# The last mixer's sigmoid gates: from three ScalarE operations to one exponential on ScalarE and add, reciprocal and multiply on VectorE

## The edit

ScalarE takes exp(-g) only and then signals VectorE. VectorE adds one in place, takes the reciprocal in place, and multiplies by the gate as before; between its three steps it waits for its own last one.

```diff
-        def sigmoid(g):
-
+        def exp_of(g):
             name, src, part = (("e_gc", t.e_gc), ("e_gd", t.e_gd))[g // 2] + (g % 2,)
             place = t.e_sig[:, 2 * g:2 * g + 2, :]
             act.wait_ge(*sig.emptied(name, part))
-            own.step(act.activation(place, src[:, 2 * part:2 * part + 2, :], ACT.Exp, scale=-1.0))
-            own.after()
-            own.step(act.activation(place, place, ACT.Ln, bias=t.ones[:, 0:1]))
-            own.after()
-            act.activation(place, place, ACT.Exp, scale=-1.0).then_inc(s.silu_tanh, 1)
+            act.activation(place, src[:, 2 * part:2 * part + 2, :], ACT.Exp, scale=-1.0).then_inc(s.silu_tanh, 1)
...
             if i % 2 == 0:
-                sigmoid(i // 2 - 1)
+                exp_of(i // 2 - 1)
...
         def gated(g):
 
             gate, part = (t.e_gc, t.e_gd)[g // 2], slice(2 * (g % 2), 2 * (g % 2) + 2)
+            place = t.e_sig[:, 2 * g:2 * g + 2, :]
             dve.wait_ge(s.silu_tanh, 8 + g + 1)
-            own.step(dve.tensor_tensor(gate[:, part, :], gate[:, part, :], t.e_sig[:, 2 * g:2 * g + 2, :], ALU.mult))
+            own.step(dve.tensor_scalar(place, place, 1.0, None, ALU.add))
+            own.after()
+            own.step(dve.reciprocal(place, place))
+            own.after()
+            own.step(dve.tensor_tensor(gate[:, part, :], gate[:, part, :], place, ALU.mult))
             own.after()
```

## The program it belongs to

```python
def layer_cd(h, w_in, w_out, log_gamma, pos, valid):
    cq, ck, cv, cg, dq, dk, dv, dg = split_cols(h @ w_in, SPLIT_CD)
    oc = retention_chunked(rotary(f(cq, C_HEADS), pos), rotary(f(ck, C_HEADS), pos), f(cv, C_HEADS), log_gamma)
    oc = head_layer_norm(oc).reshape(bsz, P, -1) * jax.nn.silu(cg)
    od = stick_breaking(hd(dq, D_HEADS), hd(dk, D_HEADS), hd(dv, D_HEADS), valid)
    od = od.reshape(bsz, P, -1) * jax.nn.silu(dg)
    return jnp.concatenate([oc, od], axis=-1) @ w_out
```

## Baseline

| what | before |
|---|---|
| time, median of 3 runs | 1197.28 us (1196.71 to 1199.34) |
| profiled execution: its own time | 1197.48 us |
| its span | 1196.2 us |
| PE busy | 1102.9 us (92%) |
| VectorE (DVE) busy | 718.4 us (60%) |
| ScalarE (ACT) busy | 534.1 us (45%) |
| chain that ended last, shares of the span | PE 75%, DVE 13%, ACT 8%, issue 3% |
| TensorE's mean granted clock | 0.949 of full speed |

### Profiler output for the unedited kernel

How to read it: one execution, slowest core, us unless ns; L and a number is a source line. 1 busy time by engine, 2 the same in 40 slices (tenths; PEclk the granted TensorE clock), 3 DMA queues, 4 the chain that set the end, 5 groups by cost and what they waited for, 6 DMA issues and landing times.

```text
span 1196.2 us, 18929 instructions
## 1 busy us (share of the span) xinstructions
PE 1102.9 (92%) x7898; PEld 1013.0 (85%) x7898; DVE 718.4 (60%) x1305; ACT 534.1 (45%) x910; POOL 19.5 (2%) x28
## 2 busy tenths in 40 slices
PE   7998889999998897899899999999999989998886
PEld 7897689999998797557899999989888769797876
DVE  4688567655566746675765555578646746645453
ACT  4444444545453242564454444444325444234542
POOL 0010000000001000000000000000000010000000
PEclk8999899999998987999999999999989979998888
DMA  8424032654552252003245555514323215322101
GB/s 328 177 89 173 22 141 106 234 189 177 209 179 105 75 181 99 1 1 110 99 170 202 196 182 176 176 71 148 112 95 128 94 49 175 107 106 94 50 33 36
DMA packets 22900, 152.27 MB, mean 127 GB/s; under 512 B 2360, under 2 KB 4552, under 8 KB 5152
## 3 DMA queue, kind: packets, MB, share of 16 engines
q1 hardware_dynamic: 20784, 144.71, 33.8%
q10 hardware_dynamic: 1632, 4.64, 1.1%
q0 software_dynamic: 400, 1.72, 0.4%
HBM read 150.00 MB, written 1.07 MB: 126 GB/s over the span
## 4 chain that ended last, share of the span: by engine, by line
PE 75%; DVE 13%; ACT 8%; issue 3%; DMA 1%; ACTq 0%; DVEq 0%
PE psum L2084 68%; DVE weights_low L1197 2%; ACT weights_high L684 2%; ACT c_prob L808 1%; PE psum L2341 1%; DVE c_raw L1354 1%; DVE c_stat L1360 1%; DMA params<-params_dram 1%; PE psum L2437 1%; ACT c_turned L816 1%; PE psum L2362 1%; PE psum L2439 1%; PE psum L2246 1%; PE psum L2465 0%; ACT d_prob L1007 0%
## 5 line engine op out<-in xcount | busy, mean ns | idle before, releaser
L1197 DVE TENSOR_TENSOR weights_low<-weight_ring,weights_high 128x1024 fp32r<-128x1024 f32 x273 | 330.4, 1223 | 258.5 <-ACT weights_high L684 256.0
L2084 PE MATMUL psum<-operand_high,weights_high 128*128 128x256 f32 (+1 forms) x1360 | 402.7, 296 | 27.0 <-DVE operand_low L1244 9.7
L684 ACT CAST weights_high<-weight_ring 128x1024 fp32r<-128x1024 f32 x273 | 282.7, 1046 | 259.2 <-PE psum L2084 254.3
L2084 PE MATMUL psum<-operand_high,weights_low 128*128 128x256 f32 (+1 forms) x1360 | 391.8, 288 | 0.0
L2084 PE MATMUL psum<-operand_low,weights_high 128*128 128x256 f32 (+1 forms) x1360 | 391.4, 288 | 0.0
L2084 PEld LDWEIGHTS psum<-operand_high,weights_high 128*128 128x128 f32 x1360 | 265.0, 195 | 32.0 <-issue 10.9
L2084 PEld LDWEIGHTS psum<-operand_low,weights_high 128*128 128x128 f32 x1360 | 264.3, 194 | 1.3
L2084 PEld LDWEIGHTS psum<-operand_high,weights_low 128*128 128x128 f32 x1360 | 264.4, 194 | 0.0
L2084 PE MATMUL psum<-hidden_high,weights_high 128*128 128x256 f32 x512 | 144.1, 281 | 0.0
L2084 PE MATMUL psum<-hidden_low,weights_high 128*128 128x256 f32 x512 | 143.1, 280 | 0.0
L2084 PE MATMUL psum<-hidden_high,weights_low 128*128 128x256 f32 x512 | 143.1, 279 | 0.0
(11 more groups left out here) (359 smaller groups left out, 1420.5 us busy)
## 6 DMA issues: line engine op xcount, KB each, us to landing
weight_ring<-weights_dram SPq DMA_DIRECT2D x137, 1024.0 KB, 4.9
constants<-constants_dram ACTq DMA_DIRECT2D x1, 2152.0 KB, 7.9
d_bias<-by_distance_dram POOLq DMA_DIRECT2D x1, 1664.0 KB, 7.5
residual<-x_t_dram ACTq DMA_DIRECT2D x2, 512.0 KB, 7.3
out_t<-squares SPq DMA_DIRECT2D x2, 512.0 KB, 3.0
constants<-constants_dram ACTq DMA_DIRECT2D x1, 945.0 KB, 9.5
params<-params_dram ACTq DMA_DIRECT2D x1, 347.0 KB, 8.2
identity<-constants_dram ACTq DMA_DIRECT2D x1, 64.0 KB, 7.8
```

What stands on the lines that cost most here:

```text
L684: nc.scalar.copy(t.w_high[:, n % SPLITS, :], raw).then_inc(s.weights_rounded, 1)
L1197: nc.vector.tensor_tensor(t.w_low[:, n % SPLITS, :], raw, t.w_high[:, n % SPLITS, :].bitcast(F32), ALU.subtract).then_inc(s.weights_split, 1)
L2084: return pe.matmul(out, lhs, rhs, start=start, stop=stop, skip_group_check=True)
```

## On the chip

The edit cost 0.99% of the run time.

| what | before | after |
|---|---|---|
| time, median | 1198.31 us (4 runs, 1196.71 to 1199.45) | 1210.34 us (4 runs, 1207.31 to 1214.22) |
| profiled execution: its own time / its span | 1197.48 / 1196.2 us | 1207.31 / 1206.0 us |
| VectorE (DVE) busy | 718.4 us | 733.6 us |
| ScalarE (ACT) busy | 534.1 us | 528.4 us |
| TensorE's mean granted clock | 0.949 | 0.946 |

The ratio is 1.0099 with a 95% interval of 1.0069 to 1.013: slower by 8 to 16 us, most likely 12. (The time before carries one run more than ahead of the prediction, made beside the changed kernel.) The profiled execution was the fastest of the four; the four granted clocks rank as the times do: 0.946 at 1207.31 us, 0.944 at 1210.14, 0.940 at 1210.53, 0.937 at 1214.22.

What follows compares the result with a forecast made beforehand. The prediction took the last mixer's chain of waits between VectorE, ScalarE and TensorE as the bound, not TensorE itself: 1197.3 - 5.6 (ScalarE's saving) + 16.8 (VectorE's added steps) = 1208.5 us, range 1203.5 to 1213.5.

Steps and rivals of the forecast that it cites:

- a chain that passes between VectorE and ScalarE: Last mixer, loop over eight stick-breaking heads: waits pass VectorE, ScalarE, VectorE, TensorE; all four gate multiplications and logarithms stand in it.
- The price of the reciprocal: VectorE, ahead of each gate multiplication: a 128x512 reciprocal, estimated at 3.5 us from two small ones at 6.5 ns an element.
- The rival: VectorE's wide reciprocal streams like the multiplication, 0.7 us; time about 1196 us; no separate chance, within 0.2% got 7%.
- The add: VectorE, ahead of each reciprocal: an add over 128x512 with one tensor operand, say 0.6 us, at most the multiplication's 0.68.
- VectorE's addition: Add, reciprocal and 0.1 us for two waits: 4.2 us a group on the chain, 16.8 us over four groups.
- ScalarE's saving: Logarithm and second exponential removed, with the step between: about 1.4 us a group on the chain, 5.6 us at most.
- TensorE's clock: Longer pauses of TensorE could lower its granted clock, adding a microsecond or two; work waiting elsewhere could hide as much.

## Looking back

### Why the prediction was right

*What bounds the stage.* The prediction took the last mixer's gates to lie on a chain that passes between VectorE and ScalarE, with TensorE waiting. That held. With VectorE's added steps alone, each gate group became longer by at least 3.84 us, the full length of the steps, and the kernel took 1216.0 us against 1197.6.

*The main cause.* The kernel is 12 us slower because VectorE's reciprocal over 128x512 takes 3.35 us and stands four times in an order for which the other engines wait. With an add of 0.43 us in its place, and every other step and wait as in the changed kernel, the time was 1193.8 us, 3.9 us below the kernel before: the whole loss hangs on this one instruction.

*The price of the reciprocal.* The prediction carried the kernel's two small reciprocals (0.156 us for 2 elements a partition, 0.352 us for 32) on in a straight line to 3.5 us for 512. Measured: 3.352 us, so from 32 to 512 it is 6.25 ns an element. The rival, that the wide one streams like a multiplication in 0.7 us, is refuted. The Trainium skill says in "VectorE: DVE Perf Modes", section "First, the fixed hardware budget", that Reciprocal is an iterative divide with a repeat count of 8; the trace agrees that it costs several times an element of the multiplication. Taken as 8 cycles an element at the 0.96 GHz of the same page's "Specifications", 512 elements would take 4.3 us, an estimate; the measured 3.35 us decides.

*The other terms.* The add was put at 0.6 us and took 0.42; with the waits, VectorE's addition was 3.84 us instead of 4.2, the term furthest off. ScalarE's saving was put at 1.4 us a group and was 1.42. The sum by durations is therefore 4 x (3.84 - 1.42) = 9.7 us, where the prediction had 11.2. The trace showed +2.43, +2.43, +3.48 and +2.44 us over the four groups, 10.8 in all. That 10.8 lies so near to 11.2 is in part luck: VectorE's term was 1.4 us too high over the four groups, and 1.05 us came from a clock that the sum had left out. The medians differ by 12.0 us and the two traced executions by 9.8, as executions also vary outside this stage; that the forecast of 1208.5 us came within 2 us of the measured 1210.3 is luck to that extent too.

*TensorE's clock.* The missing 1.05 us of the third group is the clock; the prediction had said that longer pauses of TensorE could lower it and add a microsecond or two: behind a wait of 3.96 us instead of 1.58 TensorE's twelve matmuls of a head's sums ran at a granted clock of 0.60 instead of 1.00 and took 2.81 us instead of 1.75. The Trainium skill's "TensorE: Matmul & The Clock Gate", section "What's actually happening", says that the clock falls with idleness; here the longer wait ahead of slower matmuls agrees. The wait just ahead doesn't settle it alone: in the kernel before, the first two matmuls of another head's sums took 1.19 us behind a wait of 2.43 us, and here 0.75 us behind 3.96. The clock works in both directions: with ScalarE's half of the change alone (one exponential a group, and no steps added on VectorE) the granted clock of the stage rose from 0.91 to 0.96 and the kernel became 9.9 us faster, more than the 5.7 us of the operations taken away, which the prediction had called the most that they could give. The trace shows 6.6 us of it, 1.5 of them from sums that ran at the full clock; the rest, about 3 us, is unexplained.

*Place, not amount.* With the same VectorE work, but three of the four reciprocals moved ahead of a sum for which VectorE used to wait, the kernel took 1204.6 us: about half of the loss went, though VectorE was busy just as long (733.2 us against 733.6). What a long operation costs here depends on where it stands in VectorE's order.

### What to carry to other kernels

An operation's price on another engine is read from that engine's own rows, at two sizes if there are two: operations on the same engine with the same shape differed eightfold here (0.42 and 3.35 us). Taking operations off one engine is no gain when what replaces them on another is longer and stands in the order that the chain goes through; ask first what is queued behind it. If a long operation must be there, put it behind the last result that another engine waits for, and in front of a step whose input isn't ready yet: three of the four reciprocals moved in this way took 5.8 us off.

### What the runs showed of the hardware that was not expected

- VectorE's reciprocal grows nearly in a straight line: 156 ns for 2, 352 for 32, 3352 for 512 float32 elements a partition, hence 6.5 and then 6.25 ns an element. The four of one run agreed within 2 ns.
- An add with a constant over 128x512 took 0.42 us where a multiplication of two tensors of that size took 0.68 to 0.69 us.
- In four of the five kernels compared with the one before, the time that the stage gained or lost by durations drew 1.0 to 1.5 us more with it, in the same direction, from TensorE's clock: granted 0.81 over the stage in the slowest kernel, 0.85 in the changed one, 0.91 before and 0.96 in the fastest. The fifth, with three reciprocals moved, shows no such share: there VectorE was still at the reciprocal when the sums ended.
